# Interleaving the projection of the next head group with the scan of the current one in a Mamba-2 layer

**Profile.** One profiled execution on the slowest core, in us unless ns is written; L12 is line 12 of the kernel. 1 busy time (PEld: TensorE's weight loads), 2 busy tenths in 40 slices (PEclk: granted clock), 3 DMA queues, 4 the chain that ended last, 5 costly groups with the idle time before them and its releaser, 6 DMA issues.

```text
span 8729.4 us, 88411 instructions; the slowest of 8 cores (8715.8 to 8729.4 us)
## 1 busy us (share of the span) xinstructions
PE 5655.2 (65%) x28021; PEld 2560.7 (29%) x28328; DVE 3248.9 (37%) x5668; ACT 3147.6 (36%) x5891; POOL 151.6 (2%) x287
## 2 busy tenths in 40 slices
PE   1478669845556445557988776984555645555798
PEld 1233224322222222223433322432222212222243
DVE  0122232244554454453222223224555445445423
ACT  0154431134443344452124534113444334444211
POOL 0000000000000000000000000000000000000000
PEclk9955779866656656658996576996656656665898
DMA  9811312110001101001221131211000111101122
GB/s 180 136 18 21 78 25 39 18 29 18 15 8 20 28 22 25 19 21 34 37 48 25 25 77 20 39 22 30 13 15 13 20 25 25 25 16 23 30 39 56
DMA packets 88388, 300.40 MB, mean 34 GB/s; under 512 B 16128, under 2 KB 39296, under 8 KB 64896
## 3 DMA queue, kind: packets, MB, share of 16 engines
q0 software_dynamic: 42672, 239.68, 15.6%
q1 hardware_dynamic: 45264, 55.05, 2.0%
HBM read 492.42 MB, written 41.94 MB: 61 GB/s over the span
## 4 chain that ended last, share of the span: by engine, by line
PE 47%; ACT 18%; DVE 16%; issue 12%; DMA 6%; ACTq 1%; SPq 1%; DVEq 1%; another core or an unknown queue 0%; POOL 0%; POOLq 0%
PE ps L168 46%; ACT arena L176 10%; DVE arena L179 7%; DVE tmpn L188 3%; DMA wring<-ada_w 3%; ACT rstd L176 2%; DVE rstd L188 2%; ACT arena L193 2%; PE ps L851 1%; DVE rstd L344 1%; ACT sq L176 1%; ACT hT_sb L176 1%; DMA st_out<-arena 1%; ACT tmpn L176 1%; ACTq L126 1%
## 5 line engine op out<-in xcount | busy, mean ns | idle before, releaser
L168 PE MATMUL ps<-hT_sb,wring 128*128 128x512 bf16 x10595 | 2453.1, 390 | 277.1 <-DMA wring<-w_dt 62.3
L168 PE MATMUL ps<-arena 128*64 128x128 bf16 (+4 forms) x6528 | 1166.7, 331 | 1608.8 <-DVE arena L179 1359.5
L176 ACT ACTIVATE arena<-ps 128x512 bf16<-128x512 f32 (+2 forms) x1540 | 920.1, 608 | 1965.2 <-PE ps L168 1637.4
L168 PEld LDWEIGHTS ps<-hT_sb,wring 128*128 128x128 bf16 (+1 forms) x10816 | 1072.4, 100 | 1637.5 <-issue 456.8
L179 DVE TENSOR_TENSOR arena<-arena 128x512 bf16<-128x512 bf16 (+4 forms) x2328 | 952.2, 431 | 1100.3 <-ACT arena L176 790.2
L168 PEld LDWEIGHTS ps<-arena 128*64 128x64 bf16 (+1 forms) x6528 | 683.9, 157 | 2211.4 <-issue 2209.3
L176 ACT ACTIVATE arena<-arena 128x128 bf16<-128x128 f32 (+1 forms) x2090 | 876.1, 421 | 202.2 <-DVE arena L179 56.5
L179 DVE TENSOR_TENSOR arena<-arena,ps 128x256 f32<-128x256 f32 (+1 forms) x864 | 457.7, 530 | 1143.7 <-PE ps L168 1128.4
L168 PE MATMUL ps<-arena,wring 128*128 128x512 bf16 x3264 | 737.7, 381 | 5.9
L188 DVE SCALAR_TENSOR_TENSOR xT_sb<-ps,mod,xT_sb 128x512 f32<-128x512 f32 x384 | 288.5, 751 | 634.6 <-PE ps L168 634.6
L168 PE MATMUL ps<-arena,identB 64*128 64x512 bf16 x1024 | 476.8, 625 | 0.0
(11 more groups left out here) (80 smaller groups left out, 2924.2 us busy)
## 6 DMA issues: line engine op xcount, KB each, us to landing
wring<-ada_w POOLq DMA_DIRECT2D x48, 1024.0 KB, 16.7
wring<-w_gu POOLq DMA_DIRECT2D x44, 1024.0 KB, 7.8
wring<-w_inA POOLq DMA_DIRECT2D x32, 1024.0 KB, 7.8
wring<-w_qkv POOLq DMA_DIRECT2D x24, 1024.0 KB, 10.2
wring<-w_inB POOLq DMA_DIRECT2D x32, 512.0 KB, 5.0
wring<-w_out POOLq DMA_DIRECT2D x16, 1024.0 KB, 12.1
st_out<-arena SPq DMA_DIRECT2D x128, 128.0 KB, 1.9
arena<-braw POOLq DMA_DIRECT2D x32, 448.0 KB, 4.8
```

Of the source, the lines that this page charges most:

```text
L168: self.op("pe", lambda e: e.matmul(out, lhsT, rhs, start=start, stop=stop), reads, writes)
L176: self.op("act", lambda e: e.activation(out=out, in_=in_, func=func, **kw), reads, writes)
```

**Timings so far.**

| what | value |
|---|---|
| time, median of 2 runs | 8896.61 us (8884.31 to 8908.92) |
| profiled execution: its time, span | 8731.0 us, 8729.4 us |
| PE, VectorE, ScalarE busy | 65%, 37%, 36% of the span |
| first loop body of layer 1, stream 0: projection starts | 1790.09 us |
| its transposes end, its scan runs | about 1831, to about 1854 us |
| its output stage ends, the projection of the second starts | 1907.03 us |
| bodies in stream 1, from one load of the convolution weights to the next | 122.9 us (3101.90 to 3224.78) |

**Computes.**

```python
zxbcdt = h @ w_in
xbc = jax.nn.silu(depthwise_conv_centred(xbc, conv_w, conv_b))
...
cb = jnp.einsum('bclgn,bcsgn->bcgls', cm, bm)
y_diag = jnp.einsum('bcgls,bgrcls,bcsgrp->bclgrp', cb, lmat, x)
decay_states = jnp.exp(a_cs[..., -1:] - a_cs)
states = jnp.einsum('bclgn,bgrcl,bclgrp->bcgrpn', bm, decay_states, x)
...
y_off = jnp.einsum('bclgn,bcgrpn,bgrcl->bclgrp', cm, states, jnp.exp(a_cs))
...
y = (y + x * d_skip.astype(jnp.float32)[:, None]).reshape(n, l, SSD_D_INNER)
y = rmsnorm(y * jax.nn.silu(z.astype(jnp.float32)), norm_g)
return y.astype(z.dtype) @ w_out
```

**Change tried.** The loop body is split into two generators. `genX(g)` emits the projection and the transposes, `genY(g)` the scan and the output stage. After each step of `genY(g)` one step of `genX(g+1)` is emitted: `genX` has 14 steps (six units, eight tiles), `genY` has 24 (eight scan steps, 16 pairs). What a projection leaves for the scan now has two sets of buffers. The second set lies in the half of `xT` that belongs to the other stream, which is written to DRAM before the loop and read back after the stream, with barriers. PSUM is dealt out anew: the projection has one pair of banks where it had two, the row broadcasts have three banks where they had five, their look-ahead goes from 4 to 2, and the copy of a transposed tile is split in two.

```diff
+        self.d_xsp = self.nc.dram_tensor("xsp", [128, KD, 1024], F32, kind="Internal").ap()
...
-            for g in range(8):
+            og = 1 - grp
+            okeys = [("x", kd, 2 * og + t_) for kd in range(KD) for t_ in range(2)]
+            self.dma("sp", self.d_xsp, self.xT[:, :, og * 1024:(og + 1) * 1024], okeys + [("xall",)], [("xsp",)],
+                     slot="xsp_o")
+            S.barrier()
+            free = [self.xT[:, kd, og * 1024:(og + 1) * 1024].bitcast(BF16) for kd in range(KD)]
+            xcTs = [xcT, free[0].rearrange("p (k t) -> p k t", k=2)]
+            BTs = [BT, free[1][:, 0:1024]]
+            CTs = [CT, free[1][:, 1024:2048]]
+            xtoks = [xbtok_x, free[2].rearrange("p (t c) -> p t c", t=8)]
+            Btoks = [xbtok_b, free[3][:, 0:1024].rearrange("p (t c) -> p t c", t=8)]
+            self.pools.update({"u2": [0], "tr": [5], "rbc": [2, 3, 4], "cb": [5], "y": [6, 7], "sch": [6, 7]})
+
+            def genX(g):
+                st_ = g % 2
+                xcT_, BT_, CT_, xtok_, Btok_ = xcTs[st_], BTs[st_], CTs[st_], xtoks[st_], Btoks[st_]
                 cr = cvi[0] % 2
                 cvi[0] += 1
...
                     if kind == "z":
                         yv, _ = self.yT_view(2 * g + idx)
                         self.act(yv, u, AF.Silu, uk, self.ykeys(2 * g + idx, 0) + self.ykeys(2 * g + idx, 1))
+                        yield
                         continue
...
                     self.act(dst, tbuf, AF.Silu, tkeys, [dk])
+                    yield
...
-                    self.copy(xbtok[:, tile, :], psb[:, 0:384], [("ps", tb_)], [("xbtok", tile)], eng="act")
+                    self.copy(xtok_[:, tile, :], psb[:, 0:256], [("ps", tb_)], [("xtok", st_, tile)], eng="act")
+                    self.copy(Btok_[:, tile, :], psb[:, 256:384], [("ps", tb_)], [("Btok", st_, tile)], eng="act")
+                    yield
+
+            def genY(g):
+                st_ = g % 2
+                xcT_, BT_, CT_, xtok_, Btok_ = xcTs[st_], BTs[st_], CTs[st_], xtoks[st_], Btoks[st_]
                 for sq_ in range(nseq):
...
                             self.tt(Sd, Sd, self.ps[:, sb_, 0:256], ALU.add, [("S", d), ("ps", sb_)], [("S", d)])
+                        yield
...
-                AHEAD = 4
+                AHEAD = 2
...
                     stageB(i)
                     if dirs[i][1] == 1:
                         stage2(dirs[i][0])
+                    yield
+
+            for _ in genX(0):
+                pass
+            for g in range(8):
+                gx = genX(g + 1) if g + 1 < 8 else iter(())
+                for _ in genY(g):
+                    next(gx, None)
+                for _ in gx:
+                    pass
             S.barrier()
...
+            S.barrier()
+            self.dma("sp", self.xT[:, :, og * 1024:(og + 1) * 1024], self.d_xsp, [("xsp",)], okeys, slot="xsp_i")
```

More of the change, by code:

```diff
@@ L710, in ssd_layer @@
         CT = A[:, G0 + 3072:G0 + 4096]
-        xbtok = A[:, G0 + 4096:G0 + 7168].rearrange("p (t c) -> p t c", t=8)
+        xbtok_x = A[:, G0 + 4096:G0 + 6144].rearrange("p (t c) -> p t c", t=8)
+        xbtok_b = A[:, G0 + 6144:G0 + 7168].rearrange("p (t c) -> p t c", t=8)
         sin = A[:, G0 + 7168:G0 + 11264].rearrange("p (t d c) -> p t d c", t=8, d=2)
@@ L843, in ssd_layer @@
                              uk + tkeys + [("convp", cr)], tkeys)
-                    dst, dk = {"x": (xcT[:, idx, :], ("xcT", idx)), "B": (BT, ("BT",)), "C": (CT, ("CT",))}[kind]
+                    dst, dk = {"x": (xcT_[:, idx, :], ("xcT", st_, idx)), "B": (BT_, ("BT", st_)),
+                               "C": (CT_, ("CT", st_))}[kind]
                     self.act(dst, tbuf, AF.Silu, tkeys, [dk])
+                    yield
                 for tile in range(8):
@@ L848, in ssd_layer @@
                     psb = self.ps[:, tb_, :].bitcast(BF16)
-                    for q_, (src, sk) in enumerate(((xcT[:, 0, :], ("xcT", 0)), (xcT[:, 1, :], ("xcT", 1)),
-                                                    (BT, ("BT",)))):
+                    for q_, (src, sk) in enumerate(((xcT_[:, 0, :], ("xcT", st_, 0)), (xcT_[:, 1, :], ("xcT", st_, 1)),
+                                                    (BT_, ("BT", st_)))):
                         self.op("pe", lambda e, psb=psb, q_=q_, src=src, tile=tile: e.transpose(
@@ L874, in ssd_layer @@
                             self.tt(xs[:, r, :].rearrange("p (a b) -> p a b", a=4),
-                                    xbtok[:, tile, 0:256].rearrange("p (a b) -> p a b", a=4),
+                                    xtok_[:, tile, :].rearrange("p (a b) -> p a b", a=4),
                                     tok3[:, tile, k0:k0 + 4].unsqueeze(2).to_broadcast([128, 4, 64]), ALU.mult,
-                                    [("xbtok", tile), ("tok3",)], [("xs", r)])
+                                    [("xtok", st_, tile), ("tok3",)], [("xs", r)])
                             sb_ = self.psum_alloc("sch")
-                            self.mm(self.ps[:, sb_, 0:256], xbtok[:, tile, 256:384], xs[:, r, :], True, True,
-                                    [("xbtok", tile), ("xs", r)], [("ps", sb_)])
+                            self.mm(self.ps[:, sb_, 0:256], Btok_[:, tile, :], xs[:, r, :], True, True,
+                                    [("Btok", st_, tile), ("xs", r)], [("ps", sb_)])
                             kd0 = d * 32 + 4 * g
@@ L893, in stage_cb @@
                 def stage_cb(tbl):
-                    tsl = slice(tbl * 512, (tbl + 1) * 512)
                     cb = self.psum_alloc("cb")
@@ L897, in stage_cb @@
                         tile = tbl * 4 + q_
-                        self.mm(self.ps[:, cb, q_ * 128:(q_ + 1) * 128], BT[:, tile * 128:(tile + 1) * 128],
-                                CT[:, tile * 128:(tile + 1) * 128], True, True, [("BT",), ("CT",)], [("ps", cb)])
+                        self.mm(self.ps[:, cb, q_ * 128:(q_ + 1) * 128], BT_[:, tile * 128:(tile + 1) * 128],
+                                CT_[:, tile * 128:(tile + 1) * 128], True, True, [("BT", st_), ("CT", st_)],
+                                [("ps", cb)])
                     for mi in range(2):
@@ L922, in stageA @@
                     (tbl, hp, hh2), d = dirs[i]
-                    tsl = slice(tbl * 512, (tbl + 1) * 512)
-                    h = 4 * g + hp * 2 + hh2
-                    k = d * 32 + h
+                    k = d * 32 + 4 * g + hp * 2 + hh2
                     rb = rbank[i]
@@ L952, in stageB @@
                     cnt["co"] += 1
-                    self.tt(coff[:, co, :], CT[:, tsl], eabc[:, er, :], ALU.mult,
-                            [("CT",), ("eabc", er)], [("coff", co)])
+                    self.tt(coff[:, co, :], CT_[:, tsl], eabc[:, er, :], ALU.mult,
+                            [("CT", st_), ("eabc", er)], [("coff", co)])
                     wi = cnt["W"] % 4
@@ L977, in stage2 @@
                         out = self.ps[po:po + 64, yb, qs]
-                        xl = xbtok[:, tile, hh * 64:(hh + 1) * 64]
+                        xl = xtok_[:, tile, hh * 64:(hh + 1) * 64]
                         self.mm(out, xl, Wbuf[:, wr[0], qs], True, False,
-                                [("xbtok", tile), ("W", wr[0])], [("ps", yb)])
+                                [("xtok", st_, tile), ("W", wr[0])], [("ps", yb)])
                         self.mm(out, xl, Wbuf[:, wr[1], qs], False, False,
-                                [("xbtok", tile), ("W", wr[1])], [("ps", yb)])
+                                [("xtok", st_, tile), ("W", wr[1])], [("ps", yb)])
                         for d in range(2):
@@ L987, in stage2 @@
                         yc = 2 * g + hp
-                        self.stt(ysq, xcT[:, hp, tsl], dvec[:, yc:yc + 1], self.ps[:, yb, :],
-                                 ALU.mult, ALU.add, [("xcT", hp), ("ssdv", 0), ("ps", yb)], [("sq", 0), ("sq", 1)])
+                        self.stt(ysq, xcT_[:, hp, tsl], dvec[:, yc:yc + 1], self.ps[:, yb, :],
+                                 ALU.mult, ALU.add, [("xcT", st_, hp), ("ssdv", 0), ("ps", yb)],
+                                 [("sq", 0), ("sq", 1)])
                         yv, _ = self.yT_view(yc)
@@ L1003, in ssd_layer @@
                         stageA(i + 1)
-                    if i + 1 < len(dirs) and dirs[i + 1][0][0] != dirs[i][0][0] and dirs[i + 1][1] == 0:
-                        pass
                     if dirs[i][1] == 0 and dirs[i][0][1] == 0 and dirs[i][0][2] == 0 and dirs[i][0][0] == 1:
```

**Outcome.** The changed kernel took 9797.13 us (median of 11 runs), the kernel before 8933.64 us (median of 10) beside it. 9650 us were forecast, in a range of 9250 to 9950.

A forecast was written before the change was run, and what follows sets the result against it. Waits along in-order queues, no engine full, bound the loop body. Bodies 616 us (28 times about 22), first projections 48 and spill 160 made some 820 us more; allowing for missed overlap, 9650 us, range 9250 to 9950.

The forecast's parts named there:

- The sign and the sum: Whole kernel: slower, chance 0.84 (same 0.10, faster 0.06); terms of some 820 us together, forecast 9650 us.
- A step of about 11 us at the fast matmul rate: Overlapped loop body: a convolution unit and the scan step behind it go in turn, with waits some 11 us.
- up to 20 us a body for a slow clock, of which 10 were taken: Projection's 62 matmuls, cut into bursts of 16 with longer gaps, may take twice the time: up to 20 us, 10 taken.
- The chain: Scan with projection: six units chained to the first six scan steps; with two plain steps 66 us where 64 were.
- one pair of PSUM banks: Projection beside the scan: the condition given for a convolution unit and its scan step going in turn, some 11 us.
- The first projection of a stream, 12 us more each: First projection of each of four streams: loses its second pair of banks, four times 12, 48 us.
- The output stage, about 10 us more: Output stage: six transposes now sit there, ScalarE's copies wait behind PE's output matmuls, about 10 us more a body.
- The spill, eight times about 20 us: Spill and reload between barriers: 4 MB each, scaled from 8 MB in 50.2 us; eight times about 20, 160 us.
- The other side, 8180 us by projections that vanish behind scan and output stage: Rival: 33 us of projection units vanish in 28 bodies, 924 us less against 208 more; chance of faster 0.06.

**Why the prediction was right.**

The change made the kernel 10 to 11% slower (890 us on core 0) because the interleaved order puts a projection unit and a scan step one behind the other and not beside each other, so that it gains next to nothing to set against its costs. Each engine takes its queue in order: the scan step's state copy stands on ScalarE behind the unit's Silu, and the next unit's matmuls stand on PE (TensorE) behind the scan step's small matmuls. So 16 matmuls, a convolution, a Silu and a state update run in turn, 12.3 to 13.5 us a step (8.4 and 9.7 for the two z units, which have no convolution). Eight steps took 77.8 us, where projection and scan had taken 63.5 one after the other. With the second pair of PSUM banks back, the interleaving kept and each unit's matmuls merely emitted one step ahead of its convolution, a step took 6.5 us, a body 112.8 us and the cores about 930 us less; with the second pair back alone a body took the same 143.3 us as in the change. The Trainium skill (PSUM — Partial Sum Buffer, Engine vs sequencer instructions) says that ScalarE's and VectorE's queues are strictly first in, first out, and that matmuls start in program order; these runs agree: a unit's matmuls that had their banks stayed behind two small ones, which waited 4.55 and 2.13 us.

Of the 27 us that a body of stream 0 grew, 14.3 lie in these steps and 12.7 in the output stage.

- **The sign and the sum.** Forecast: some 820 us more over 8897, cut to 9650 for overlap that might have been missed. That is 753 us over the 8897; on core 0 the change cost 890 us (8729.4 to 9619.6). The parts from the traces: 28 overlapped bodies, 27 us more each in stream 0 and 20.5 in stream 1, 665 us; the first projection of four streams, 24.5 us each, 98; eight transfers of the spill, about 13.6 us each, 109; four last output stages, 3.5 us each, 14. Together 886. Part of the nearness is luck: the forecast put the first projections some 50 us too low and the spill some 51 too high. The bodies grew by 24 us in the mean, where 22 were forecast. One hidden gain there was: in stream 1 the scan of the kernel before takes 30.6 us (3193.4 to 3224.0), 7 more than in stream 0, as it goes over four sequences; the changed kernel's bodies are equally long in both streams, so these 7 us were hidden.
- **A step of about 11 us at the fast matmul rate, up to 20 us a body for a slow clock, of which 10 were taken.** The chain was right. With interleaving and the second pair of banks, a step took 10.8 us where the 16 matmuls took 3.61, and 13.4 where they took 6.22. In the change they took 5.1 to 6.2 us, which is 2 us a unit and about 12 a body; the other 2 us of the 14.3 are what the chain itself costs, as forecast (66 us where 64 were). With the new order a step took 6.5 us behind matmuls of 3.61 us and 6.6 behind matmuls of 5.30. So the order is what holds a step back: it is worth 4.3 us a step at the fast rate and more at the slow one, and the slow rate up to 2.6 us in the old order and 0.1 in the new one.
- **The reason given for the chain was in part wrong.** The prediction began it with "one pair of PSUM banks". With the second pair back and nothing else changed, a body took the same 143.3 us; the order of the queues is enough by itself. But one pair is enough by itself too: with the interleaving undone and one pair kept, a projection took 60.4 us instead of 42.8, and the kernel 9649 us. Only with both undone was it at 9067 us. Either fault alone makes matmuls and convolution take turns: by the spans of the cores, undoing the interleaving alone gave nothing back (9614.8 to 9643.4 us for 9611.7 to 9623.9), the second pair alone some 90 us, and both together some 550.
- **The first projection of a stream, 12 us more each.** It was 24.5 us: the loss of the second pair costs the wait, as forecast, and through the wait also the clock: five of its six bursts of 16 matmuls took 5.3 to 6.3 us, which the term left out.
- **The output stage, about 10 us more.** It was 12.7 us. About 9 came with the six transposed tiles, and 3.6 were there with the transposes kept out of it, with the smaller parts of the change (look-ahead, broadcast banks, buffers). The prediction had not counted these: with the interleaving undone and two pairs of banks they and the split copies still cost 6.7 us a body, 214 us in all, and with the spill some 340 of the 890 us.
- **The spill, eight times about 20 us.** It was 13.6 us for 4 MB; the load of 8 MB at the kernel's start, from which it was scaled, ran beside other loads.
- **The other side, 8180 us by projections that vanish behind scan and output stage.** In the kernel as changed, eight steps took 77.8 us, more than projection and scan in turn; only the 7 us of stream 1 were hidden. With the new order a body fell 3.4 us below that of before in stream 0 and 10.3 in stream 1, and the spill, about 109 us, took most of that back.

**What to carry to other kernels.**

To overlap two chains on engines that take their queues in order, it isn't enough to alternate their steps: a step that itself goes from PE to ScalarE to VectorE and back drags the other chain behind it. Emit the producer of a step (the matmuls) one turn before its consumer (the convolution and the Silu), with a buffer for each, and look in the timeline whether a line starts before the one above it ends. Where two faults each make the same work take turns, mend both before judging either.

**What the runs showed of the hardware.**

The rate of the matmuls fell where they came in bursts with waits between them. In the projection with one pair of banks and no interleaving, the same 16 matmuls of 128x512 took 5.15 to 5.91 us behind waits of 4.2 to 4.3 us, at a granted clock of 0.60 to 0.69 in the mean of such a burst, between its levels of 0.50 (1.2 GHz) and 1.00 (2.4 GHz), and 3.61 us behind a wait of 1.26 us, at 1.00. So a wait of 4.3 us cost PE another 1.5 to 2.3 us. The length of one wait alone does not decide it: a burst took 3.61 us behind 2.84 us in the interleaved kernel with two pairs, but 5.29 us behind 2.71 us in the changed kernel, and behind 2.23 us the kernel with the new order shows both 3.61 and 5.30.

The Trainium skill (TensorE: Matmul & The Clock Gate, HAM oscillation — how this bites in real kernels) describes a kernel whose short bursts of matmuls, with waits for DMA between them, start at the slow clock every time. The bursts of 5.15 to 5.91 us agree, though here the waits were for a convolution.
